# Second layer: ScalarE's eviction between the two high pieces of the next unit, VectorE's first low piece ahead of the maxima

### What does this kernel compute?

```python
def swa_layer(x, k, v, norm_w, w_in, sinks, w_out, attend):
    h = rmsnorm(x, norm_w)
    q, gate = jnp.split(h @ w_in, [Q_WIDTH], axis=-1)     # 2048 -> 2048 + 2048
    o = attend(q.reshape(B, L, N_Q_HEADS, HEAD_DIM), k, v, sinks).reshape(B, L, Q_WIDTH)
    return x + (o * jax.nn.silu(gate)) @ w_out

def sink_softmax(s, sinks):
    ...
    return jax.nn.softmax(jnp.concatenate([s, col], axis=-1), axis=-1)[..., :-1]
```

### What does the change do?

On ScalarE the next unit's second high piece moves behind the eviction of the present unit and the copy of the transposed probabilities. On VectorE the next unit's first low piece moves ahead of the maxima. The instructions are the same ones, as many as before.

```diff
 # ScalarE
             for u in range(U_B, U_OUTB):
                 if u + 1 < U_OUTB:
-                    high(u + 1)
+                    high(u + 1, (0,))
                 keep(FIRST[u])
                 if u == U_B:
                     value_keep(3)
                 if u - 1 in PROBS_OF:
                     probs_keep(PROBS_OF[u - 1])
+                if u + 1 < U_OUTB:
+                    high(u + 1, (1,))
                 if u - 1 in SCORES_OF:
                     probs(SCORES_OF[u - 1])
             high(U_OUTB, (0,))
...
 # VectorE
             for u in range(U_B, U_OUTB):
+                if u + 1 < U_OUTB:
+                    split(u + 1, (0,))
                 if u - 1 in SCORES_OF:
                     maxima(SCORES_OF[u - 1])
-                if u + 1 < U_OUTB:
-                    split(u + 1, (0,))
                 if u in GATED_OF:
                     window_gate(GATED_OF[u])
                 if u + 1 < U_OUTB:
```

### What does the profiler show before the change?

One profiled execution on the slowest core, in us unless ns is written; L12 is line 12 of the kernel. 1 busy time (PEld: TensorE's weight loads), 2 busy tenths in 40 slices (PEclk: granted clock), 3 DMA queues, 4 the chain that ended last, 5 costly groups with the idle time before them and its releaser, 6 DMA issues. The chain is left out here.

```text
span 926.3 us, 19300 instructions; the slowest of 8 cores (897.1 to 926.3 us)
## 1 busy us (share of the span) xinstructions
PE 825.2 (89%) x8225; PEld 676.8 (73%) x8225; DVE 539.0 (58%) x747; ACT 591.9 (64%) x911; POOL 190.7 (21%) x147
## 2 busy tenths in 40 slices
PE   3789999999999999898999999989996988787775
PEld 1348788877887777687876888659993986676665
DVE  3894755506772507563503954019987669788386
ACT  4567786647786646584636796325765677777475
POOL 0680311301130201121300310014887400000000
PEclk9999999999999979999978999859996999888699
DMA  9915758542888612867532578315972579788293
GB/s 270 330 30 188 246 202 276 212 151 91 273 258 265 220 55 92 272 183 259 197 158 92 193 225 312 137 45 179 319 274 94 192 246 338 275 283 334 94 349 132
DMA packets 29813, 193.13 MB, mean 208 GB/s; under 512 B 3308, under 2 KB 5484, under 8 KB 7680
## 3 DMA queue, kind: packets, MB, share of 16 engines
q1 hardware_dynamic: 29312, 190.19, 60.3%
q0 software_dynamic: 416, 1.70, 0.6%
HBM read 186.46 MB, written 5.93 MB: 208 GB/s over the span
## 5 line engine op out<-in xcount | busy, mean ns | idle before, releaser
L504 PE MATMUL PB<-H,w_hi_t 128*128 128x266 f16 (+1 forms) x1504 | 401.7, 267 | 13.0 <-POOL H L1611 7.7
L505 PE MATMUL PB<-H,w_hi_t 128*128 128x266 f16 (+1 forms) x1504 | 403.6, 268 | 0.0
L506 PE MATMUL PB<-H,w_lo_t 128*128 128x266 f16 (+1 forms) x1504 | 400.9, 267 | 0.0
L842 ACT ACTIVATE junk<-raw 128x2048 bf16<-128x2048 f32 x120 | 228.9, 1907 | 73.1 <-DMA raw<-in_w 70.3
L504 PEld LDWEIGHTS PB<-H,w_hi_t 128*128 128x128 f16 x1504 | 150.6, 100 | 39.6 <-issue 10.9
L1241 DVE SCALAR_TENSOR_TENSOR w_lo_t<-raw,SCL,w_hi_t 128x2048 f16<-128x2048 f32 x72 | 169.3, 2391 | 2.5 <-ACT w_hi_t L854 1.3
L506 PEld LDWEIGHTS PB<-H,w_lo_t 128*128 128x128 f16 x1504 | 149.7, 100 | 14.9
L505 PEld LDWEIGHTS PB<-H,w_hi_t 128*128 128x128 f16 x1504 | 148.1, 98 | 14.8
L1568 POOL TENSOR_SCALAR SCL<-SCL,XS 128x1 f32<-128x1 f32 x28 | 36.6, 1307 | 450.5 <-DVE SCL L1188 450.5
L1241 DVE SCALAR_TENSOR_TENSOR w_lo_t<-raw,EARLY_SCL,w_hi_t 128x2048 f16<-128x2048 f32 x48 | 111.8, 2348 | 15.0 <-ACT w_hi_t L854 15.0
L478 PE MATMUL PB<-H,w_hi_t 128*128 128x68 f16 x768 | 86.7, 204 | 19.2 <-DVE w_lo_t L1241 15.1
(11 more groups left out here) (211 smaller groups left out, 1044.8 us busy)
## 6 DMA issues: line engine op xcount, KB each, us to landing
raw<-in_w SPq DMA_DIRECT2D x168, 1024.0 KB, 8.6
AR<-in_xT SPq DMA_DIRECT2D x4, 1064.0 KB, 12.3
AR<-in_s SPq DMA_DIRECT2D x4, 512.0 KB, 5.3
out_state_prompt<-AR SPq DMA_DIRECT2D x4, 512.0 KB, 12.2
out_state_sample<-AR SPq DMA_DIRECT2D x4, 512.0 KB, 12.6
AR<-in_xT SPq DMA_DIRECT2D x1, 1568.0 KB, 7.4
CST<-in_consts SPq DMA_DIRECT2D x1, 940.0 KB, 22.7
out_y<-AR SPq DMA_DIRECT2D x2, 272.0 KB, 2.1
```

Source lines behind the costliest of these rows:

```text
L504: mm(bank, w_high, high, start=(k == 0), stop=False)
L505: mm(bank, w_high, low, start=False, stop=False)
L506: last = mm(bank, w_low, high, start=False, stop=(k == NK - 1))
L842: A(junk[:], x, ACT.Square, accum_out=sums).then_inc(w_stat, 1)
```

### What were the times without the change?

| what | before |
|---|---|
| time, median of 3 runs | 933.23 us (lowest 927.73) |
| profiled execution, its time | 928.29 us |
| its span, slowest core | 926.3 us |
| TensorE busy | 825.2 us, 89% |
| VectorE busy | 539.0 us, 58% |
| ScalarE busy | 591.9 us, 64% |
| first matmul of the second layer's units | 751.6 us |
| ten us from 772: TensorE, VectorE, ScalarE busy | 7.15, 9.77, 8.81 us |
| ten us from 802: TensorE, VectorE, ScalarE busy, granted clock | 8.23, 7.98, 7.28 us, 0.77 |
| two us from 784: granted clock | 0.50 |

### What did the forecast say?

No engine full in the second layer's units; VectorE sets the pace where all carry attention work. The loop adds 10 us, gains take off 5: some 5 more than about 931, so 936 us, range 923 to 950.

### Did it help?

The kernel now needs 3.4% more time.

The kernel takes 962.38 us after the change (median of 6 runs) against 930.75 us before it (6 runs): a ratio of 1.0337, 95% interval 1.0295 to 1.0378. Medians are over all runs and ratios over the undisturbed ones alone, as in some runs the cores of one die show a lower clock, so a ratio need not be the quotient of two medians. The profiled execution after took 957.76 us, its slowest core 955.8.

A forecast was written before the change was run, and what follows sets the result against it.

The forecast's parts named there:

- The loop: Second layer's projection units: eviction and copy, high piece, low piece, half a projection, 7.2 us; 10 us over about 13 units.
- The 0.2 us of signals: In the unit-to-unit path of the second layer: signals between its pieces take some 0.2 us, by estimate.
- VectorE's pace in the densest stretch: Second layer's units that carry attention work: VectorE sets the pace, about 6.7 us a unit, from 13.37 us over two.
- The strongest way to end not slower: Earlier evictions shorten TensorE's idle time; two half-clock stretches vanish, each worth about 4 us; the kernel takes 925 us.
- The two gains: Second layer: 3 us from evictions no longer behind the second high piece, 2 us from the maxima's wait behind a low piece.
- evictions that no longer stand behind a high piece: ScalarE, where TensorE finishes during the second high piece (2.01 us): that piece no longer precedes the eviction; 3 us gained.
- maxima behind a low piece: VectorE: the maxima's wait for scores, 0.68 us in the row shown, lies behind a low piece; 2 us gained.

### Why was the prediction wrong?

The direction was right, the size was not: about 5 us were forecast and 31.6 came.

**The main cause.** ScalarE's second high piece was moved behind the eviction, which put about 2 us into the path from one unit's projection to the next: both the next low piece and the exponentials now wait for it, and TensorE waits for them. With this move alone the kernel lost 4.1% (964.06 against 925.23 us, interval 3.3 to 4.9%), with VectorE's reordering alone 0.4% (929.6 us, 0.0 to 0.8%). In the whole change the second layer's sixteen units take 154.3 us instead of 118.5; of the 35.8 us, 21.0 are idle time of TensorE, nearly all of it waits for the exponentials (9.3 more) and for the low piece (10.6 more), and 14.8 are the same matmuls at a lower clock.

**The loop: right in length, wrong in what it replaced.** The prediction added up eviction and copy, high piece, low piece and half a projection to 7.2 us a unit; the trace after has such a gap, from one eviction's start to the next, of 7.2 us (810.15 to 817.31). The 0.2 us of signals in it, an estimate that no row showed, is borne out: 0.16 us pass there between the end of each piece and the start of the next. The prediction set the loop against 6.7 us, VectorE's pace in the densest stretch, and so got 0.5 to 0.8 us a unit. This is the step that failed first. VectorE ran ahead in that stretch: the evictions there began at 778.33, 788.00 and 798.23, 9.7 and 10.2 us apart, with 3.95 us of waiting for TensorE ahead of each of the last two. And the stretch was not the rule: of the fifteen gaps, the ten in which TensorE does not wait for exponentials took 6.0 us on average before, six of them 4.7 to 5.6, because a unit's two high pieces were written while the projection before it still ran. In the kernel before:

```profile
756.91 3.89 ACT L854 ACTIVATE w_hi_t<-raw,EARLY_SCL 128x2048 f16<-128x2048 f32 x2
```

The eviction followed at 760.73 without a wait, 4.7 us after the one at 756.05. After the change the ten gaps take 7.8 us on average: 17.5 us in all, where 10 were put for the whole stage.

**The step that was missing: the exponentials.** Late exponentials were put at nothing. The prediction followed the moved piece to VectorE's low piece only. In ScalarE's order it also stands ahead of the exponentials, and TensorE's next scores overwrite the banks that the exponentials read, so they wait for them; as TensorE works in order, the next projection waits too. TensorE's waits for the exponentials rose from 6.2 to 15.5 us, and the five gaps that have them from 8.7 to 12.5 us on average: 19.4 us in all. With 1.9 us of unread ScalarE work ahead of each group's exponentials in the kernel before, and nothing else changed, the stage took 144.4 us instead of 118.5. These 19.4 us and the 17.5 us of the other ten gaps make up the growth of the fifteen gaps, 37.0 us.

**The clock went the other way.** The strongest way to end not slower was that earlier evictions shorten TensorE's idle time and two stretches at half clock vanish, about 4 us each, a price for which it gave no row. The idle time grew by 21.0 us in the stage, and the granted clock fell from 0.89 to 0.77, which made the same matmuls 14.8 us longer. With 470 matmuls put into the idle time, whose result nobody reads, the clock was 0.96 and the stage 143.2 us; with 270 of them 0.93 and 139.6. So about 15 of the 36 us hang on the clock, by an estimate from the 14.8 us and from the 14.7 us between 154.3 and 139.6; the longer loops brought it down.

**The two gains did not come.** 3 us were put for evictions that no longer stand behind a high piece: only one of the fifteen gaps became shorter, by 0.2 us. 2 us were put for maxima behind a low piece: with that order alone the stage was 2.5 us longer and not shorter, and the waits for the exponentials 7.7 us instead of 6.2; the cores differ by more than 2.5 us, so the size is uncertain.

**What stays open.** How the loss divides between the two loops is not settled. Delayed exponentials alone cost 25.9 of the 35.8 us, by a trace from another session than that of the kernel before. The loop through the low piece was not seen alone: with the exponentials ahead of the moved piece the stage still took 147.4 us, but TensorE's waits for the exponentials were 10.0 us there, above the 6.2 of before. Whether the change would be harmless with scores in banks of their own was not tried.

### What carries over to other kernels?

When a piece of work is moved behind a wait on an engine that runs in order, list everything that stands behind its new place in the queue, and follow each to the engine that waits for it; the cost came here as much from the exponentials, which nobody had moved, as from the piece itself. Work for the next unit that filled an engine's wait cost nothing here, and behind the wait it became part of a loop: compare the loop with the pace of every kind of unit, not with the densest one. Where TensorE's clock is part of the time, add to new idle time what the work around it then costs at half speed: here 14.8 us on top of 21.0.

### What did the runs show of the hardware?

TensorE's granted clock was the surprise. Stretches of 1 and 2 us on core 5 after the change (us, TensorE's busy time and matmuls, clock, DMA share, GB/s):

```profile
756.00:757.00 1.00, 0.00 (x0) 1.00 1.08 451
758.00:760.00 2.00, 1.97 (x35) 0.50 0.33 61
...
766.00:768.00 2.00, 2.00 (x39) 0.50 0.84 201
...
852.00:854.00 2.00, 1.55 (x48) 1.00 0.81 336
```

At 0.50, the 1.2 GHz level, 39 matmuls fill 2.00 us; at 1.00, 2.4 GHz, 48 take 1.55. The clock fell after a wait of 2.05 us for the low piece: it was still 1.00 from 756 to 757, in the middle of that wait, TensorE went on at 757.27, and from 758 the clock was 0.50. It then stayed there while TensorE was full (766 to 768), and was back at 1.00 from 772. The Trainium skill, "TensorE: Matmul & The Clock Gate", section "What's actually happening", says that the clock has these two levels and that a monitor sets it by how busy the engine has been lately; the trace agrees, and the runs with unread matmuls (0.77 to 0.96 over the stage) show that for this kernel such matmuls hold it up. What was not expected is that 1.4 us more of idle time in a gap (21.0 us over fifteen) brought the mean clock of the whole stage down by 0.12, and that extra matmuls made the stage shorter.
